# A two-unit RWKV-7 scan: preparing the next tile in ten small steps, each level's product in two banks, and an earlier copy of the modulation rows

## What was changed

- `RW_AHEAD` has ten entries in place of three, one at each late step from Y2 to U but none at out: scan0, scan1, sums, keys, kmul, bmul, fA, fR, fB, fK. VectorE does one cumulative sum in each of the first two; `sums` is now two operations on 2 columns and one on 256; the other 256-column ones come one by one.
- The rate factor (before: L1318 twice on VectorE) is made on ScalarE in `keys`. ScalarE's three exponentials of 128x256 become six of 128x128 that subtract the middle sum by their bias, so that the tile `Wm` and its instruction are gone. `kmul` waits for ScalarE (`rw_pre`).
- A Z level writes its two products one after the other, into banks 1 and 2, each with a signal of its own; VectorE adds each with an instruction of 256 columns. Y waits for D0, Z for D1.
- All four scores steps use bank 3, so each waits for the mask of the head before.
- ScalarE copies the modulation rows at `out`, straight behind their matmuls in the list.
- In every pair of `RW_ORDER` the unit that is in its late half comes first.

```diff
-RW_DD = LEVELS + 3
+RW_Z, RW_DD = 2 * LEVELS - 1, 2 * LEVELS + 1
 N_ATT = 3 * 4 + 3 * 4 + 3 + 3
-VEC_STEPS = 252
+VEC_STEPS = 242
...
+    INCS.update({f"rw_mod{b}": NT - 1, f"rw_modc{b}": NT - 1, f"rw_pre{b}": 2 * NT})
+    INCS.update({f"rw_{name}{b}": NT * LEVELS for name in ("y", "yc")})
+    INCS.update({f"rw_sc{b}": NT * 4, f"rw_masked{b}": NT * 4, f"rw_z{b}": NT * RW_Z, f"rw_dd{b}": NT * RW_DD})
...
-        Wc, Wm, Ec = (carve(at, 2, P) for _ in range(3))
+        Wc, Ec = (carve(at, 2, P) for _ in range(2))
+        neg63, rest = carve(at, 2), carve(at, 2)
...
-                self.DD = carve(at, 4, 2, HD)
+                self.D0, self.D1 = (carve(at, 4, HD) for _ in range(2))
...
-        RW_AHEAD = {("Y", 2): "sums", ("Z", 2): "products", ("Y", 3): "factors"}
+        RW_AHEAD = {("Y", 2): "scan0", ("Z", 2): "scan1", ("Y", 3): "sums", ("Z", 3): "keys", ("Y", 4): "kmul",
+                    ("Z", 4): "bmul", ("Y", 5): "fA", ("Z", 5): "fR", "W": "fB", "U": "fK"}
         RW_HALF = [slice(0, HD), slice(HD, P)]
         RW_ORDER = [(b, 0, step) for b in range(2) for step in RW_AHEAD.values()]
         for t in range((NT * 2 + 1) * len(RW_STEPS) // 2):
-            for b in range(2):
+            for b in sorted(range(2), key=lambda b: -((t - b * (len(RW_STEPS) // 2)) % len(RW_STEPS))):
                 n, k = divmod(t - b * (len(RW_STEPS) // 2), len(RW_STEPS))
                 if 0 <= n < NT:
                     RW_ORDER.append((b, n, RW_STEPS[k]))
...
                     if step == "sums":
                         act.wait_ge(sem[f"rw_sums{b}"], l * INCS[f"rw_sums{b}"] + n + 1)
                         A(g.e12[:, n % 2, 0, :].unsqueeze(2), Wc[:, :, 63:64], ACT.Exp)
-                        A(g.e12[:, n % 2, 1, :].unsqueeze(2), Wm[:, :, P - 1:P], ACT.Exp)
-                        for dst, src, sign in (((eR, Wm, 1.0), (eB, Wm, -1.0), (eA, Ec, 1.0)) if b == 0 else
-                                               ((eR, Ec, -1.0), (eB, Ec, 1.0), (eA, Wm, -1.0))):
-                            i = A(dst[:, :, :], src[:, :, :], ACT.Exp, scale=sign)
-                        i.then_inc(sem[f"rw_exp{b}"], 1)
+                        A(g.e12[:, n % 2, 1, :], rest, ACT.Exp)
+                        for dst, src, sign in (((eR, Wc, 1.0), (eB, Wc, -1.0), (eA, Ec, 1.0)) if b == 0 else
+                                               ((eR, Ec, -1.0), (eB, Ec, 1.0), (eA, Wc, -1.0))):
+                            for p in range(2):
+                                i = A(dst[:, p, :], src[:, p, :], ACT.Exp, scale=sign, bias=neg63[:, p:p + 1] if sign > 0 else Wc[:, p, 63:64])
+                        i.then_inc(sem[f"rw_pre{b}"], 1)
+                    elif step == "keys":
+                        T = slice(RW_TILE[b][n] * P, (RW_TILE[b][n] + 1) * P)
+                        if n:
+                            act.wait_ge(sem[f"rw_masked{b}"], l * INCS[f"rw_masked{b}"] + 4 * n)
+                        for p in range(2):
+                            i = A(g.BK[:, 1, p, :], aT[:, b, p, T], ACT.Identity, scale=PV("k_a", p), bias=one_ka[:, p:p + 1])
+                        i.then_inc(sem[f"rw_pre{b}"], 1)
+                    elif step == "out" and n < NT - 1:
+                        m = 2 * n + b
+                        act.wait_ge(sem[f"rw_mod{b}"], l * INCS[f"rw_mod{b}"] + n + 1)
+                        nc.scalar.copy(ada_rows[m // 4][:, P * (m % 4):P * (m % 4) + P], g.bank(2)[:, 0:P]).then_inc(sem[f"rw_modc{b}"], 1)
                     elif step == "transpose":
-                        if n:
-                            m = 2 * (n - 1) + b
-                            act.wait_ge(sem[f"rw_mod{b}"], l * INCS[f"rw_mod{b}"] + n)
-                            nc.scalar.copy(ada_rows[m // 4][:, P * (m % 4):P * (m % 4) + P], g.bank(2)[:, 0:P]).then_inc(sem[f"rw_modc{b}"], 1)
                         act.wait_ge(sem[f"rw_tp{b}"], l * INCS[f"rw_tp{b}"] + n + 1)
                         nc.scalar.copy(g.BKt[:, :, :].rearrange("p a b -> p (a b)"), g.bank(2))
                         nc.scalar.copy(g.Vt, g.bank(3)[:, 0:2 * P]).then_inc(sem[f"rw_tpc{b}"], 1)
...
                         if h == 0:
                             pe.wait_ge(sem[f"rw_tpc{b}"], l * INCS[f"rw_tpc{b}"] + n_ + 1)
-                        elif h >= 2:
-                            pe.wait_ge(sem[f"rw_masked{b}"], l * INCS[f"rw_masked{b}"] + 4 * n_ + h - 1)
+                        else:
+                            pe.wait_ge(sem[f"rw_masked{b}"], l * INCS[f"rw_masked{b}"] + 4 * n_ + h)
                         rhs = g.AR[hb:hb + HD, n_ % 2, p, :, :].rearrange("p a t -> p (a t)")
-                        o = g.bank(2 + h % 2)
+                        o = g.bank(3)
                         mm(o[:, 0:256], g.BK[hb:hb + HD, 0, p, :], rhs, start=True, stop=True)
                         mm(o[:, 256:512], g.BK[hb:hb + HD, 1, p, :], rhs, start=True, stop=True).then_inc(sem[f"rw_sc{b}"], 1)
...
                     elif step[0] == "Y":
                         i = step[1]
-                        pe.wait_ge(sem[f"rw_dd{b}"], l * INCS[f"rw_dd{b}"] + RW_DD * n_ + i + 1)
+                        pe.wait_ge(sem[f"rw_dd{b}"], l * INCS[f"rw_dd{b}"] + RW_DD * n_ + max(1, 2 * i))
                         if i < LEVELS - 1:
                             pe.wait_ge(sem[f"rw_x{b}"], l * INCS[f"rw_x{b}"] + (LEVELS - 1) * n_ + i + 1)
                             pe.sem_inc(sem["past"], 1)
                             for h in range(4):
                                 for rows in RW_HALF:
-                                    last = mm(g.bank(0)[rows, HD * h:HD * h + HD], g.X[i % 2][rows, h, :], g.DD[rows, h, 0, :], start=True, stop=True)
+                                    last = mm(g.bank(0)[rows, HD * h:HD * h + HD], g.X[i % 2][rows, h, :], g.D0[rows, h, :], start=True, stop=True)
...
                     elif step[0] == "Z":
                         i = step[1]
                         pe.wait_ge(sem[f"rw_yc{b}"], l * INCS[f"rw_yc{b}"] + LEVELS * n_ + i + 1)
-                        if i == LEVELS - 1:
-                            pe.wait_ge(sem[f"rw_dd{b}"], l * INCS[f"rw_dd{b}"] + RW_DD * n_ + LEVELS + 2)
+                        if i:
+                            pe.wait_ge(sem[f"rw_dd{b}"], l * INCS[f"rw_dd{b}"] + RW_DD * n_ + (2 * i + 1 if i < LEVELS - 1 else RW_DD - 1))
                         pe.sem_inc(sem["past"], 1)
                         if i < LEVELS - 1:
-                            z = g.bank(1).rearrange("p (h a t) -> p h a t", h=4, a=2)
                             for h in range(4):
                                 for rows in RW_HALF:
-                                    mm(z[rows, h, 0, :], g.DD[rows, h, 1, :], g.Y[rows, h, :], start=True, stop=True)
+                                    last = mm(g.bank(1)[rows, HD * h:HD * h + HD], g.D1[rows, h, :], g.Y[rows, h, :], start=True, stop=True)
+                            last.then_inc(sem[f"rw_z{b}"], 1)
+                            for h in range(4):
                                 for rows in RW_HALF:
-                                    last = mm(z[rows, h, 1, :], g.Y[rows, h, :], g.DD[rows, h, 1, :], start=True, stop=True)
+                                    last = mm(g.bank(2)[rows, HD * h:HD * h + HD], g.Y[rows, h, :], g.D1[rows, h, :], start=True, stop=True)
                         else:
...
-                    if step == "sums":
+                    if step == "scan0":
                         if (b, n) == (1, 0):
                             for p in range(2):
...
-                        for p in range(2):
-                            v(V.tensor_tensor_scan(Wc[:, p, :], ones, ldT[:, b, p, T], 0.0, ALU.mult, ALU.add))
-                        v(V.tensor_tensor(Wm[:, :, :], Wc[:, :, :], Wc[:, :, 63:64].to_broadcast([P, 2, P]), ALU.subtract))
-                        out(f"rw_sums{b}", V.tensor_tensor(Ec[:, :, :], Wm[:, :, :], ldT[:, b, :, T], ALU.subtract))
-                    elif step == "products":
-                        for p in range(2):
-                            v(V.tensor_scalar(g.BK[:, 1, p, :], aT[:, b, p, T], PV("k_a", p), one_ka[:, p:p + 1], ALU.mult, ALU.add))
+                        v(V.tensor_tensor_scan(Wc[:, 0, :], ones, ldT[:, b, 0, T], 0.0, ALU.mult, ALU.add))
+                    elif step == "scan1":
+                        v(V.tensor_tensor_scan(Wc[:, 1, :], ones, ldT[:, b, 1, T], 0.0, ALU.mult, ALU.add))
+                    elif step == "sums":
+                        v(V.tensor_scalar(neg63.unsqueeze(2), Wc[:, :, 63:64], -1.0, None, ALU.mult))
+                        v(V.tensor_tensor(rest.unsqueeze(2), Wc[:, :, P - 1:P], Wc[:, :, 63:64], ALU.subtract))
+                        out(f"rw_sums{b}", V.tensor_tensor(Ec[:, :, :], Wc[:, :, :], ldT[:, b, :, T], ALU.subtract))
+                    elif step == "kmul":
+                        dve.wait_ge(sem[f"rw_pre{b}"], l * INCS[f"rw_pre{b}"] + 2 * n + 2)
```

(27 more changed lines are left out.)

7 lines of the change are left out of this document (2 added, 5 removed).

## The computation

```python
def rwkv_step(s, inp):
    decay, kk, kka, k, v, r = inp
    sa = jnp.einsum('dbhvk,dbhk->dbhv', s, -kk)
    s = s * decay[..., None, :] + sa[..., None] * kka[..., None, :] + v[..., None] * k[..., None, :]
    return s, jnp.einsum('dbhvk,dbhk->dbhv', s, r)
...
    m = jax.nn.silu(cond) @ p['ada_w'] + p['ada_b']      # shift, scale and gate, twice
```

## Baseline

| | us |
|---|---|
| median of 3 runs | 2846.64 (2846.49 to 2849.37) |
| the profiled execution's own time | 2847.48 |
| its span | 2845.8 |
| scan of layer 1, from the first cumulative sum to the last `out` | 153.3 to 473.5 |
| scan of layer 2 | 1563.7 to 1883.2 |
| busy over the span: PE, DVE, ACT, POOL | 2501.9, 771.8, 557.6, 349.0 |

### Its profile

One profiled execution on the slowest core, in us unless ns is written; L12 is line 12 of the kernel. 1 busy time (PEld: TensorE's weight loads), 2 busy tenths in 40 slices (PEclk: granted clock), 3 DMA queues, 4 the chain that ended last, 5 costly groups with the idle time before them and its releaser, 6 DMA issues.

```text
span 2845.8 us, 57676 instructions
## 1 busy us (share of the span) xinstructions
PE 2501.9 (88%) x23118; PEld 1496.3 (53%) x23118; DVE 771.8 (27%) x1878; ACT 557.6 (20%) x1074; POOL 349.0 (12%) x392
## 2 busy tenths in 40 slices
PE   5978888989968999999869787889799599999996
PEld 3557767547553444444445666775475444444443
DVE  1255544126231100000123655441261400000011
ACT  3221112246130000000032111113470300000000
POOL 0011110007000111111000111100170001111110
PEclk8977889988978999999989789899899699999998
DMA  6102110410506999999751011213105179999995
GB/s 266 53 27 87 61 61 33 126 49 2 207 37 234 398 401 400 399 396 396 264 197 60 31 61 69 83 31 98 48 2 207 49 303 396 396 393 402 401 400 209
DMA packets 95160, 550.17 MB, mean 193 GB/s; under 512 B 12576, under 2 KB 21344, under 8 KB 35200
## 3 DMA queue, kind: packets, MB, share of 16 engines
q1 hardware_dynamic: 80352, 516.06, 45.8%
q0 software_dynamic: 14624, 31.60, 4.6%
HBM read 518.87 MB, written 28.74 MB: 192 GB/s over the span
## 4 chain that ended last, share of the span: by engine, by line
PE 69%; issue 15%; DVE 10%; DMA 2%; POOL 2%; ACT 1%; DVEq 0%; SPq 0%; POOLq 0%; ACTq 0%
PE psum L1147 24%; PE psum L1154 12%; PE psum L781 6%; PE psum L1094 5%; PE psum L896 2%; PE psum L878 2%; PE psum L898 2%; PE psum L861 1%; PE psum L739 1%; PE psum L1135 1%; POOL arena L497 1%; PE psum L1071 1%; PE psum L862 1%; PE psum L1107 1%; PE psum L1060 1%
## 5 line engine op out<-in xcount | busy, mean ns | idle before, releaser
L1147 PE MATMUL psum<-arena,mixT 128*64 128x512 f32 x3072 | 677.7, 597 | 3.7 <-DVE mixT L1526 1.7
L1147 PEld LDWEIGHTS psum<-arena,mixT 128*64 128x64 f32 x3072 | 218.4, 138 | 414.3 <-issue 413.2
L1154 PE MATMUL psum<-arena,mixT 128*32 128x256 f32 x6144 | 344.8, 380 | 0.0
L1154 PEld LDWEIGHTS psum<-arena,mixT 128*32 128x32 f32 x6144 | 193.1, 110 | 172.8 <-issue 51.9
L1534 DVE TENSOR_TENSOR hT<-hT,psum 128x512 f32<-128x512 f32 x32 | 22.0, 687 | 731.6 <-PE psum L1147 731.6
L996 PE MATMUL psum<-hT,stream 128*128 128x512 f32 (+1 forms) x640 | 180.8, 442 | 10.2 <-DMA stream<-in_w_in 10.2
L477 POOL TENSOR_TENSOR arena<-arena,cst 128x256 f32<-128x256 f32 x100 | 81.3, 820 | 761.5 <-PE psum L878 407.7
L781 PE MATMUL psum<-hT,stream 128*128 128x128 f32 (+1 forms) x576 | 162.0, 442 | 4.0 <-ACT hT L584 4.0
L532 POOL DMA_INDIRECT acc_rows<-hT x32 | 50.1, 1565 | 892.3 <-ACT hT L712 864.0
L996 PEld LDWEIGHTS psum<-hT,stream 128*128 128x128 f32 x640 | 99.7, 194 | 90.4 <-issue 87.0
L1094 PE MATMUL psum<-mixT,stream 128*128 128x128 f32 (+1 forms) x512 | 140.6, 435 | 0.0
(11 more groups left out here) (284 smaller groups left out, 3003.2 us busy)
## 6 DMA issues: line engine op xcount, KB each, us to landing
arena<-in_w_gate SPq DMA_DIRECT2D x128, 1024.0 KB, 8.2
arena<-in_w_up SPq DMA_DIRECT2D x128, 1024.0 KB, 14.3
arena<-in_w_down SPq DMA_DIRECT2D x128, 1024.0 KB, 15.5
stream<-in_ada_w SPq DMA_DIRECT2D x32, 1024.0 KB, 5.1
stream<-in_w_in SPq DMA_DIRECT2D x24, 1024.0 KB, 5.0
arena<-in_ada_w SPq DMA_DIRECT2D x16, 1024.0 KB, 9.5
stream<-in_w_out SPq DMA_DIRECT2D x8, 1024.0 KB, 5.5
acc_rows<-mixT POOLq DMA_DIRECT2D x10, 512.0 KB, 7.4
```

Of the source, the lines that this page charges most:

```text
L1147: last = mm(out[HD * half:HD * half + HD, :], lhs(k), ring[:, first + k // 2, k % 2, 512 * half:512 * half + 512], start=k == 0, stop=k == ...
L1154: last = mm(out[TC * quarter:TC * quarter + TC, :], lhs(k), ring[:, first + k // 2, k % 2, 256 * quarter:256 * quarter + 256], start=k == ...
```

## On the chip

New time over old: 0.9747, so faster.

The changed kernel takes 2773.39 us (median of 4 runs, 2769.78 to 2776.47) against 2846.56: a ratio of 0.9747 (95% interval 0.9732 to 0.9762), 73 us less. The forecast was 2746, the range 2702 to 2800. The profiled execution took 2776.47 us, its span 2774.8; against the profiled one of before that is 71.0 less, where the sum had 100.8.

What follows compares the result with a forecast made beforehand. Waits in the two scans (VectorE's pile, ScalarE's late copy), no full engine, were the bound. From 2847.48: fourteen halves -94.0, first halves -6.0, unprepared -2.6, last unit -3.6, start +5.4 gave 2746.7, put at 2746; range 2702 to 2800.

Steps and rivals of the forecast that it cites:

- The new half: Step-by-step replay of a prepared scan half: 23.65 us at full clock, 24.3 us with the clock loss.
- TensorE's own work: Floor of a prepared half, from the unprepared half less its waits plus missing modulation rows: 20.9 us at full clock.
- The first spell: TensorE idle ahead of Y4 while Z3's D0 add waits behind VectorE's preparation and the mask of scores 0: 1.75 us.
- The smaller stalls: Later waits in a prepared half, at Y5 0.2, Z0 0.2, W 0.35 and U 0.25 us.
- ScalarE's pieces: In a prepared half, six half-width exponentials take 1.3 us and two `keys` 0.4; `kmul` waits 0.2 us.
- Clock: Loss per prepared half from a low-clock stretch after the one idle spell: at most 1.75 us, taken as 0.65.
- the start: Start of each layer's scan, both units prepared in a row with nothing hiding ScalarE: +2.7 us each, +5.4 together.
- A: Rival: TensorE full in the prepared halves, at 21 to 23 us; 2710 us at 22.0; chance 0.18.
- B: Rival: a new queue or low clock holds prepared halves at 25.6 to 29 us; 2797 at 27.5; chance 0.23.
- C: Rival: one-bank scores steps wait for masks and stop TensorE; halves 33.1 us, 2880 us in all; chance 0.03.
- D: Rival: `kmul` waiting for ScalarE bunches VectorE again; 2763 or 2823 us; chance 0.05 together with other losses.
- The signs that were named: Halves near 24 us alike, no copy wait, one 1.5 to 2 us spell, clock above 0.9, transposes 1 us later.

Runs made afterwards that it cites:

- taking the pile further apart: Changed kernel with scans a step earlier, sums behind Z3's adds, ScalarE's keys at Z2 and exponentials behind Y4's copy: 2758.2 us.
- Bunching again: Changed kernel with its preparation hung on three late steps (Y2, Z2, Y3) again, all else kept: 2797.3 us.
- copy and order as before: Changed kernel with the modulation rows' copy back at the next transpose step and unit 0 first in every pair: 2783.1 us.
- Filling the spell: Changed kernel with unused matmuls behind the first step of prepared halves: 2784.7 us with 56 products, 2770.6 us with 32.
- spreading alone: Changed kernel with the D0 add waiting for both products and old copy and order, leaving the ten-piece preparation: 2830.9 us.
- the fastest kernel: The kernel with the pile taken further apart, plus unit 1's first tile prepared beside unit 0's first steps: 2739.5 us.

## Review

### Why the prediction was right, point by point

**What bounds it.** Right for the waits: VectorE's pile between the Z adds and the copy behind the exponentials were the two places, TensorE's visible waits fell from 5.7 to 2.4 us a half, and taking the pile further apart gained 15 us. The experiments that undo one part are weaker support than they look. Bunching again cost 24 us, but mostly by the clock and not by a longer pile; copy and order as before cost 10 us, with overlapping runs. The two kinds of half were also read from one row each: with unit 0 late they are 33.1 to 34.4 us at 0.74 to 0.85, with unit 1 late 28.0 to 30.1 at 0.83 to 0.94.

**The new half: 24.3 forecast, 25.9 measured.** The terms, at full clock first: 23.65 against 24.64.
- *TensorE's own work, 20.9: too small by 1.06.* The failed step is the cut of the natural experiment. I measured the unprepared half from the `out` of one unit to the `out` of the other and took it for 22 steps. But with unit 0 always first, the half that ends with unit 0's `out` leaves the other unit's scores 3 behind its end marker, and its predecessor had its own in front of the marker. A half of the kernel before has 22 steps only on the mean: 21 with unit 0 late, 23 with unit 1 late. This row of the kernel before shows it, just outside the window that ends at 449.68 by VectorE and at 449.57 on TensorE:

```profile
449.57 0.70 PE L861 MATMUL psum<-arena 64*128 64x256 f32 x2
```

  The counts said so too, and before the result: the prepared halves in the earlier trace rows have 440 and 448 matmuls in turns, where equal halves would have 444. The unprepared one has 397, and 401 in the changed kernel's third window: four matmul records of one scores step, priced at 1.06 us. With it the own work is 21.95 us, and adding 2.25 + 0.39 gives the 24.6 measured.
- *The first spell, 1.75: measured 2.25.* Right place, right releaser. 0.4 of the difference is L1327, two columns, which took 0.57 us beside GpSimd's L479 and 0.17 elsewhere. The scan L1323 was longer than priced too, 0.95 us, but it ended 0.36 us before the product of Z2 was ready and delayed nothing.
- *The smaller stalls, 1.0: measured 0.39*, at W alone in this half. The waits for ScalarE's copies and for Z4's add did not show.
- *ScalarE's pieces.* Six half-wide exponentials took 1.85 us and not 1.3: each lasted 0.387 us and the next followed after 0.29, where the whole ones had 0.400 and 0.31. The prediction's 293 ns did not come either. Width alone does not explain it. The new ones also take their bias from a column in SBUF, and such an operand has its price in other rows of the same kernel (columns as in the earlier trace rows, with what ended the idle time; the second has a scale from a column, the first has none):

```profile
L719 ACT ACTIVATE hT<-psum 128x256 f32<-128x256 f32 x32 | 12.3, 384 | 426.7 <-PE psum L1165 426.7
L724 ACT ACTIVATE hT<-psum,hT 128x256 f32<-128x256 f32 x32 | 15.2, 474 | 93.7 <-PE psum L1165 93.7
```

  That is 90 ns for one operand more, though the two also differ in function. The `keys`, 128 columns with scale and bias both from columns, lasted 0.480 each, 93 ns above the exponentials. An estimate from the two-column exponential without such an operand (L631, 187 ns) and the 256-column one (400 ns) gives 293 ns for 128 columns, and 293 + 93 is the 387 measured. An exponential of 128 columns without the bias was not run. The two `keys` took 0.87, not 0.4. `kmul` waited 0.41 us for them, not 0.2, hidden within a half as forecast.
- *Clock, 0.65: measured 1.3* (362.70 less 14 x 24.64 is 17.7 us). This is the term with the least ground under it. Filling the spell raised the clock in most halves; what else sets it stays open.

**The sum.** Fourteen halves -71.5 (forecast -94.0): 14.8 for the missed scores step, 7 for the first spell, 8.5 less for the smaller stalls, 9 for the clock. From the first scan instruction to the first `out`: +2.0 and +1.6 us (forecast -0.3 each, as +2.7 for the start and -3.0 for the first half). The start is the part that was mis-sized, as this window of the changed kernel shows, columns as in the earlier trace rows:

```profile
158.12 0.42 DVE L1332 TENSOR_TENSOR arena<-arena 128x256 f32<-128x256 f32 x1 [2.88 <-ACT arena L642]
...
160.90 1.12 PE L849 MATMUL psum<-cst,arena 128*128 128x128 f32 x4 [11.58 <-DVE arena L1342]
...
165.00 1.84 ACT L635 ACTIVATE arena<-arena 128x128 f32<-128x128 f32 x6
...
170.93 0.43 DVE L1349 TENSOR_TENSOR arena<-psum,cst 128x256 f32<-128x256 f32 x1
```

VectorE stands 2.88 us for ScalarE's eight instructions, once per unit; the first transposes come at 160.90 against 158.81, and the start costs 3.9 us by the first mask of near, not 2.0. The unprepared halves came out at 21.72 and 21.44, no gain where 1.3 each was forecast: the waits did go (0.54 is the one left for an add), but the window now holds the scores step. The last unit alone gained 2.1 and 1.8 us, 1.8 forecast. -71.5 + 3.6 + 0.1 - 3.9 = -71.7, against -71.0 measured. So the time is in the range 2702 to 2800 but above its main part, 2725 to 2767, and even that closeness owes 8.5 us to stalls that were put too high.

**The rivals.** A (TensorE full, halves of 21 to 23) is out: its floor was the mis-measured one. B is what part of the result is: the clock term doubled and the meeting with L479 costs about 0.4 us a half; its cases began at 25.6, and the measured mean, 25.9, lies there. The meeting that it priced, that of the cumulative sum, cost nothing; the two-column instruction's did. C (scores through one bank) did not happen: in the changed kernel's halves no scores step waits for a mask; the one such wait in layer 1's scan is 0.5 us in the solo start. (Its time was also added up wrongly: 16 halves of 8.8 us more than 24.3 give 2887, not 2880.) No kernel with scores in two banks was run, so this rests on the waits. D is real but small, 0.41 us a half, and larger at the start.

**The signs that were named** mostly came: both kinds of half alike, no wait ahead of the transposes, one spell ahead of Y4 released by the add of Z3 (2.25, said 1.5 to 2), first transposes later (by 2 us, said 1). The clock was above 0.9 on the mean of each layer (0.95 and 0.91), but at 0.87 in five of the fourteen halves.

**What failed on the way** is how the parts work alone: the expectation of 2790 to 2806 for spreading alone was 25 us off. The replay of the new half had taken all three parts together, and told nothing on each.

### What to carry to other kernels

When a stretch without the disputed work is used as a natural experiment, count its instructions against a stretch with it before taking its length: a cut at one engine's marker can leave a step out. When several small delays share one chain, measure them together and in pairs, since each alone can bring much less than its share; and read beside each time the waits and the clock, for a part can cost its time through the clock with no wait grown. And when an instruction is cut in two, price all its operands: here the half-wide pieces, each with a bias from SBUF, lasted as long as the whole.

### What the runs showed of the hardware

- On ScalarE an exponential of 128x128 with its bias from a column in SBUF took 0.387 us, one of 128x256 without 0.400; they follow each other 0.29 and 0.31 us apart (1.85 us for six, 1.01 for three). One operand more from a column went with 0.09 us more at equal width: 474 against 384 ns, and 480 against 387.
- A two-column VectorE instruction with one tensor input took 0.57 us beside a GpSimd instruction and 0.17 alone. The Trainium skill (SBUF — State Buffer, SBUF: two separate sides) has an exclusive lock that a VectorE instruction takes in some modes. The trace agrees with a lock here: the instruction ended at 348.11, where GpSimd's, 346.25 + 1.83, had ended at 348.08. Whether it ran in such a mode no run shows.
- The same half with the same work and nearly the same visible waits took 25.38 us at full clock and 30.83 at a mean of 0.78. Which halves fall differed between layers and kernels: in the fastest kernel four in one layer and none in the other, with no wait above 0.9 us in either. With 32 products in the idle spell ten of fourteen halves were at full clock, without them four; the bunched kernel, with no wait over 1.4 us in them, had none. What else brings it down is open.
- In some executions TensorE stands 0.7 to 1.9 us within a run of like matmuls, with nothing but "issue" as the releaser. What it waits for there was not tried.
